# A two-layer encoder step on one core: bias rows stored head by head, first weights rounded at other points

## The diff under test

The one store of all eight bias rows leaves ScalarE's queue. SyncE stores one head's row (broadcast 128 times, 196 KB) ahead of that head's load: head 0 once the three first weight tiles are split, head h+1 right behind the load of head h. Each load waits for its own store. `rel_rows` moves to a place that nothing else uses, and ScalarE's wait for the store, ahead of the first keys, goes. ScalarE rounds the K tile of head 0 behind square 13 of 0 to 17, the Q tile behind the last square, and the V tile behind the first root; GpSimd splits the K tile behind the seventh block's addition instead of behind the eighth.

```diff
-        rel_rows = place(S0 + 2832, [8, RELW])
+        rel_rows = place(S0 + 14336, [8, RELW])
...
+            def store_bias_rows(h):
+
+                sp.wait_ge(rel_copied, 1)
+                sp.dma_start(rel_dram.ap().rearrange("p h j -> h p j")[h:h + 1, :, :],
+                             rel_rows[h:h + 1, :].unsqueeze(1).broadcast_to([1, P, RELW])).then_inc(rel_stored, 16)
+
             def load_bias(h):
 
+                sp.wait_ge(rel_stored, 16 * (h + 1))
                 if h:
                     sp.wait_ge(bias_masked, h)
                 if h >= 2:
                     sp.wait_ge(max_done, 18 * (h - 1))
                 sp.dma_start(bias[h % 2], skewed(rel_dram, h)).then_inc(bias_loaded, 16)
+                if h < HA - 1:
+                    store_bias_rows(h + 1)
...
-            sp.wait_ge(rel_stored, 16)
+            store_bias_rows(0)
             load_bias(0)
...
+                if b == 7:
+                    split_qkv(0, 0)
-            for kind in range(3):
+            for kind in (1, 2):
                 split_qkv(kind, 0)
...
                 act.activation(rel_rows, ps[0:8, 7, 0:RELW], ACT.Copy).then_inc(rel_copied, 1)
-                act.wait_ge(rel_copied, 1)
-                act.dma_start(rel_dram.ap().rearrange("p h j -> h p j"), rel_rows.unsqueeze(1).broadcast_to([8, P, RELW])).then_inc(rel_stored, 16)
...
                 if g == 3:
                     bias_rows_kept()
...
-            for kind in range(3):
-                qkv_weights_high(kind, 0)
+                if g == 13:
+                    qkv_weights_high(0, 0)
+            qkv_weights_high(1, 0)
+
             act.wait_ge(setup_g, 5)
 
             def first_high(steps):
                 for j in steps:
                     if j in (0, 2, 5):
                         root(0, (0, 2, 5).index(j))
+                    if j == 0:
+                        qkv_weights_high(2, 0)
...
-            act.wait_ge(rel_stored, 16)
```

More of the change, by code:

```diff
@@ L1526, in bias_rows_kept, with qkv_weights_high @@
                 act.activation(rel_rows, ps[0:8, 7, 0:RELW], ACT.Copy).then_inc(rel_copied, 1)
-                act.wait_ge(rel_copied, 1)
-                act.dma_start(rel_dram.ap().rearrange("p h j -> h p j"), rel_rows.unsqueeze(1).broadcast_to([8, P, RELW])).then_inc(rel_stored, 16)
+            def qkv_weights_high(kind, h):
+                j = 3 * h + kind
+                if h:
+                    act.wait_ge(qkv_loaded, 16 * (j - 1))
+                    act.wait_ge(job_done, job_number("KQV"[kind], h - 1, 2) + 1)
+                else:
+                    act.wait_ge(qkv_first[kind], 16)
+                act.activation(qkv_hi[kind], qkv_raw if h else first_raw[kind], ACT.Copy).then_inc(qkv_high, 1)
             for g in range(18):
```

## What the kernel has to compute

```python
h = rmsnorm(x, w['attn_norm'][i])
# diff_attn:
qkv = h @ w_qkv                                   # 1024 -> 3 * 8 * 128
s = jnp.einsum('bhqmd,bhkmd->mbhqk', q2, k2).astype(jnp.float32) * (DK_A ** -0.5)
s = s + t5_bias(qpos, kpos, table)[None, None]    # one bias row set per head
mask = (kpos[None, :] // CHUNK) <= (qpos[:, None] // CHUNK)
s = jnp.where(mask, s, NEG)
p = jax.nn.softmax(s, axis=-1)
a = p[0] - lam * p[1]
```

## Baseline

| | |
|---|---|
| median of 3 runs | 3273.85 us (3272.37 to 3278.74) |
| the profiled execution | 3272.59 us |
| span in its trace | 3270.8 us |
| TensorE busy | 3063.6 us (94%) |
| VectorE busy | 2027.8 us (62%) |
| ScalarE busy | 1124.3 us (34%) |
| GpSimd busy | 987.9 us (30%) |
| chain that ended last | PE 75%, DVE 11%, issue 6%, ACT 5%, DMA 2% |

### Its profile

One profiled execution on the slowest core, in us unless ns is written; L12 is line 12 of the kernel. 1 busy time (PEld: TensorE's weight loads), 2 busy tenths in 40 slices (PEclk: granted clock), 3 DMA queues, 4 the chain that ended last, 5 costly groups with the idle time before them and its releaser, 6 DMA issues.

```text
span 3270.8 us, 49958 instructions
## 1 busy us (share of the span) xinstructions
PE 3063.6 (94%) x18913; PEld 2940.3 (90%) x18913; DVE 2027.8 (62%) x3239; ACT 1124.3 (34%) x2374; POOL 987.9 (30%) x591
## 2 busy tenths in 40 slices
PE   5999999899999999998987999999999999999997
PEld 5888888798999999998977888889899999999897
DVE  4666666426666665557776777762666666555775
ACT  4555555313222212222430666651322221222242
POOL 2122222221222222222324778753122222222231
PEclk7999999999999999999998999999999999999998
DMA  4122222311111111111114121321111111111111
GB/s 120 56 71 65 69 65 88 105 39 39 46 41 45 46 45 45 39 46 54 42 28 116 38 58 51 96 79 46 39 46 40 46 46 46 46 40 46 54 39 61
DMA packets 255627, 182.04 MB, mean 56 GB/s; under 512 B 26860, under 2 KB 238524, under 8 KB 255420
## 3 DMA queue, kind: packets, MB, share of 16 engines
q1 hardware_dynamic: 239576, 163.53, 16.5%
q10 hardware_dynamic: 15844, 15.54, 1.7%
HBM read 142.54 MB, written 36.50 MB: 55 GB/s over the span
## 4 chain that ended last, share of the span: by engine, by line
PE 75%; DVE 11%; issue 6%; ACT 5%; DMA 2%; POOL 1%; SPq 0%; DVEq 0%; ACTq 0%; POOLq 0%
PE ps L951 22%; PE ps L953 21%; PE ps L952 21%; PE ps L1118 2%; ACT t L1588 2%; PE ps L1250 2%; PE ps L1071 2%; PE ps L1054 2%; PE ps L1138 1%; DMA t<-in_w_qkv_a 1%; DVE t L2081 1%; DVE t L2004 1%; DVE ps L1996 1%; DVE t L1925 1%; ACT t L1644 1%
## 5 line engine op out<-in xcount | busy, mean ns | idle before, releaser
L951 PE MATMUL ps<-t,t 128*128 128x384 f32 (+1 forms) x4920 | 1650.3, 335 | 78.0 <-DVE t L1964 25.4
L953 PE MATMUL ps<-t,t 128*128 128x384 f32 (+1 forms) x4920 | 1615.2, 328 | 0.0
L952 PE MATMUL ps<-t,t 128*128 128x384 f32 (+1 forms) x4920 | 1614.2, 328 | 0.0
L951 PEld LDWEIGHTS ps<-t,t 128*128 128x128 f32 x4920 | 930.6, 189 | 128.4 <-issue 48.8
L952 PEld LDWEIGHTS ps<-t,t 128*128 128x128 f32 x4920 | 931.8, 189 | 0.2
L953 PEld LDWEIGHTS ps<-t,t 128*128 128x128 f32 x4920 | 930.6, 189 | 0.0
L770 POOL TENSOR_TENSOR t<-t,t 128x1024 fp32r<-128x1024 f32 x181 | 473.0, 2614 | 1266.5 <-ACT t L1695 1263.1
L1886 DVE TENSOR_TENSOR t<-t,ps 128x384 f32<-128x384 f32 x528 | 260.3, 524 | 146.3 <-PE ps L953 144.2
L2175 DVE TENSOR_SCALAR t<-t 128x2 f32 (+1 forms) x88 | 16.8, 191 | 439.9 <-ACT t L1721 439.9
L1695 ACT ACTIVATE t<-t 128x1024 fp32r<-128x1024 f32 x130 | 138.0, 1061 | 413.9 <-PE ps L953 413.9
L1709 ACT ACTIVATE t<-ps 128x384 f32<-128x384 f32 x176 | 86.6, 493 | 504.0 <-PE ps L953 504.0
(11 more groups left out here) (161 smaller groups left out, 3347.6 us busy)
## 6 DMA issues: line engine op xcount, KB each, us to landing
t<-in_w_ffn_in SPq DMA_DIRECT2D x88, 512.0 KB, 3.7
t<-in_w_ffn_out SPq DMA_DIRECT2D x44, 512.0 KB, 3.3
t<-in_w_qkv_a SPq DMA_DIRECT2D x24, 512.0 KB, 3.9
t<-in_w_ple_gate SPq DMA_DIRECT2D x16, 512.0 KB, 3.7
out<-t SPq DMA_DIRECT2D x32, 192.0 KB, 2.1
t<-in_w_o_a SPq DMA_DIRECT2D x8, 512.0 KB, 4.1
t<-in_w_q_b SPq DMA_DIRECT2D x8, 512.0 KB, 4.5
t<-in_w_o_b SPq DMA_DIRECT2D x8, 512.0 KB, 4.0
```

The lines of the kernel that those rows point to most:

```text
L951: pe.matmul(out, a_hi, b_hi, start=start, stop=False, skip_group_check=True)
L952: pe.matmul(out, a_hi, b_lo, start=False, stop=False, skip_group_check=True)
L953: return pe.matmul(out, a_lo, b_hi, start=False, stop=stop, skip_group_check=True)
```

## Timing with the edit

About level: a run takes 0.49% less time than it did.

The changed kernel takes 3258.4 us (median of 4 runs, 3255.35 to 3259.08), against 3273.11 us for the kernel before beside it (4 runs). The ratio is 0.9951, 95% interval 0.9936 to 0.9965: 14.7 us faster. The span of the profiled execution went from 3270.8 to 3257.3 us.

The account below looks back on a forecast made before the run. The prediction took the opening to be bound by TensorE's wait for three weight tiles held back by the bias store. From 3273.85 us it took 19 for the earlier first projection and 1 for the clock: 3254 us, range 3249 to 3263.

Parts of the forecast that it names:

- the bias store that left the way of the weight tiles: Opening: the bias store holds back the three first weight tiles; without it the weights are in by 26 us.
- The first projection at about 35.5 us, 19 us earlier: Opening: squares end at 28.54 us, then roundings 1.04 and 1.06, root and first normalised tile 4.45, third rounding at most 1.06.
- That can return at most the 1.37 us: First projections: TensorE pauses less, so their half clock may go, returning at most the 1.37 us ScalarE waited for them.
- the shift reached the end: Behind the opening: a dependent stream on a busy TensorE, so the earlier start should carry through to 3254 us.
- One head's 0.197 MB takes 4.5 us: Head 0's store, starting near 37 us: at the old store's rate, 0.97 MB in 22 us, it is there in time.
- the feared way to no gain: Head 0's store: rate is per source partition, an eighth, 36 us; bias arrives at 76 us, time about 3276 us.
- As if half the engines were empty: Opening, about 24 to 49 us: DMA share near one half; the store alone takes 40.3% of sixteen engines.
- a late bias: Head 0's bias: at 76 us, 2 us later than before, about 3276 us; at 58 us, 3 us of gain go.

## Afterwards

### Why the prediction was right, and which steps missed

The forecast was 3254 us, 3249 to 3263, for a store that no longer delays the first weight tiles. The changed kernel took 3258.4 us, ratio 0.9951 (0.9936 to 0.9965): 14.7 us gained of the 20 forecast.

**The main cause is the bias store that left the way of the weight tiles, and it was forecast.** With the new stores (one head's bias row at a time, behind the weight tiles) and the old rounding order the kernel took 3256.02 us, 16.9 us under the kernel before beside it: the whole gain. With the new rounding order and the old store it took 3271.5 us against 3272.89, ratio 0.9999 (0.9989 to 1.0008): nothing. In the kernel before the third weight tile was rounded at 49.18 us, when the store's packets ran out; in the changed one at 32.11 us, and all loads of the opening were over at about 25.5 us (forecast: 26).

**"The first projection at about 35.5 us, 19 us earlier" missed by 3.9 us: the wait of VectorE for GpSimd was left out.** The projection came at 39.40 us, 15.3 us earlier. The terms as stated add up to more than 35.5: 28.54 (the end of ScalarE's squares for the RMSNorm) + 1.04 + 1.06 + 4.45 + 1.06 = 36.15 us, of which the last, the third rounding, was an upper bound. Against 36.15 the steps went as follows. The first rounding, moved between the squares, cost at most 0.2 us instead of 1.04, and the RMSNorm's first root was ready at 32.20 us, 0.9 us sooner than the sum had it. The third rounding cost nothing, since ScalarE had to wait for VectorE anyhow. But the first normalised tile, which in the kernel before started as soon as the root was ready, started 5.2 us behind it, at 37.43 us.

The sum took this step over from a stretch in which VectorE had nothing else to do. In the changed kernel it lies where GpSimd subtracts for the three weight splits (29.37 to 37.04 us), and VectorE instructions with two inputs stand still beside them: the tile started once the splits were over. Moving the first split behind GpSimd's last addition of squares freed VectorE's copies 3.2 us sooner and gained nothing, because the lambda product (a small VectorE product ahead of the first tile), 0.28 us when alone, then lasted 4.33 us, to the end of the splits. With two of the three splits replaced by clearing (which leaves the low part of two weight tiles out) the product took 0.28 us again and the first projection came at 34.05 us, 6.66 us behind the start of the rounding that follows the squares. With the three subtractions it was 10.71 us, and the forecast's terms for the same way are 1.06 + 4.45 + 1.06 = 6.57. That kernel took 3251.23 us, ratio 0.9932 (0.9915 to 0.9949), an interval that overlaps that of the changed kernel. The Trainium skill, page "SBUF — State Buffer", section "Who interferes with whom", says that a VectorE instruction with two SBUF inputs contends with a GpSimd instruction that reads SBUF and not with one that only writes it. By that rule the subtractions stop VectorE and the clearing doesn't; the traces agree (4.33 us against 0.28).

**"That can return at most the 1.37 us" of the half clock, entered as 1 us: the bound held, 0.7 us came back.** The granted clock was still 0.5 from 38 to 44 us, and the first projections took 0.52 us each, as before. At the first keys 16.0 us were won against 15.3 at the first projection, so 0.7 us came back: ScalarE's wait for the projections fell from 1.37 to 0.66 us. From 80 to 85 us the granted clock was 0.66 where the kernel before had 1.00 in the same work (96 to 101 us), both behind a pause of TensorE of 3.05 us, and the transposes that it began at 98.38 us began at 83.69 us, 14.7 us earlier instead of 16.0. Why the clock fell there was not tried. Behind that the shift reached the end nearly whole, as forecast: the span ended 13.5 us, the median 14.7 us, shorter. Executions of one kernel differ by more than what is left: those of the kernel with the clearing took 3246.68 us at a mean granted clock of 0.983 and 3261.86 at 0.978.

**"One head's 0.197 MB takes 4.5 us" was too small by half.** From its issue at 37.48 us to its load's at 46.30 us the store of head 0's row took 8.8 us; in its undisturbed part it ran at 26 GB/s, and the 4.5 us had been worked out with the old store's 44 GB/s. This cost nothing: the bias was masked at 48.46 us, and GpSimd, which masks it, then still waited 7.73 us for the first keys. So the feared way to no gain, 36 us for one partition, did not come. Yet the fear had a true core: the rate goes with the source partitions, 26 GB/s from one and 49 GB/s from eight, so half of it and not an eighth. The Trainium skill, page "SBUF — State Buffer", section "Door 1: The DMA port swizzle", puts partitions 0 to 3 on one DMA port and 4 to 7 on another, at 32 bytes per cycle of 850 MHz each; by that rule one row has an estimated 27 GB/s and eight rows 54, and the traces agree within a tenth. No run reads two rows of one port against two rows of two, so the runs by themselves don't tell the port from the partition.

**"As if half the engines were empty" fits the traces (45.2% of sixteen engines for the store of eight rows with nothing beside it), but the engines were not what made the store slow.** With eight one-row stores at the old place in place of the one, the queue took 84.1% of the sixteen engines (from 30 to 43 us) and moved 34 GB/s in place of 44, the third weight tile was rounded only at 66.98 us and the kernel took 3285.78 us in its one run, 12.9 us more than before, part of it because issuing them held ScalarE for 31.20 us. The store is slow by its source and keeps the engines it sits on busy, 0.70 us for each 1536-byte packet from one partition; the weights have to share those engines.

**The forecast did not price the head-by-head form by itself.** With one store of all eight rows at the new place the weights were as early (first projection 16.7 us earlier than before), but the bias came at 72 us, TensorE stopped for 17.05 us ahead of the first scores, and the kernel took 3276.55 us, ratio 1.0012 (1.0002 to 1.0021). The forecast took a late bias to cost only what it is late against the kernel before. Here the first scores began at 73.26 us, 0.2 us sooner than before, and the kernel was still 3.6 us slower; TensorE ran at a granted clock of 0.51 from 73 to 78 us behind its pause, where it had 1.00 before. Leaving the weights' way and storing only what the first head needs are both necessary; the rounding order is neither.

### What to carry to other kernels

A transfer that nobody waits for yet can still set the end: look for a stretch in which the DMA share sits at a fraction and small urgent loads land late, and issue the idle transfer behind them, cut to the piece that is needed first. When a wait goes away, the steps that stood behind it move next to other work; before their old durations are added up, check what GpSimd and VectorE do at the new place. Here a store that read one or eight partitions over and over was bound by them (26 and 49 GB/s), and spreading it over more DMA engines only put it in the way of more loads.

### What was not expected of the hardware

- Beside three GpSimd subtractions in a row (29.58 to 36.58 us, about 2.35 us each) a VectorE instruction that started at 32.41 us, during the second, lasted 4.33 us, through the whole third. Beside the same three (29.89 to 36.91 us) in the kernel with the old rounding order, one that started at 32.72 us lasted 1.99 us and was done as the third began; the first normalised tile was then held to the end of the third. What decides between the two is not shown.
- One partition was read by DMA at 26 GB/s and a 1536-byte packet held its engine for 0.70 us; from eight partitions it was 49 GB/s and 0.22 us.
- Eight stores of 192 KB issued in a row held ScalarE's instruction stream for 31.20 us, while SyncE's eight, one per head, took 0.5 us each.
